# A two-block language-model layer stack on one core: one norm moved ahead of a weight slab, the first slab in halves, the last norm's products reordered

**Profiler page.** How to read it: one execution, slowest core, us unless ns; L and a number is a source line. 1 busy time by engine, 2 the same in 40 slices (tenths; PEclk the granted TensorE clock), 3 DMA queues, 4 the chain that set the end, 5 groups by cost and what they waited for, 6 DMA issues and landing times.

```text
span 1892.4 us, 25549 instructions
## 1 busy us (share of the span) xinstructions
PE 1873.7 (99%) x10800; PEld 1638.8 (87%) x10800; DVE 1462.4 (77%) x1173; ACT 1160.8 (61%) x956; POOL 29.3 (2%) x25
## 2 busy tenths in 40 slices
PE   9999999999999999999999999999999999999998
PEld 7999998899887998999888888888888888888886
DVE  6585877756665767644889889898898898988986
ACT  5455555535444544444777777777777776777775
POOL 0022000000000000010000000000000000000000
PEclk9999999999999999999999999999999999999999
DMA  9544465555553465542899999999999999999994
GB/s 314 156 142 149 164 211 190 188 179 178 178 178 132 157 200 179 181 152 90 305 377 357 364 334 353 374 371 370 329 355 380 366 364 346 338 379 373 365 369 161
DMA packets 253033, 503.81 MB, mean 266 GB/s; under 512 B 7744, under 2 KB 89792, under 8 KB 252400
## 3 DMA queue, kind: packets, MB, share of 16 engines
q1 hardware_dynamic: 252272, 499.41, 74.3%
q0 software_dynamic: 496, 2.56, 0.4%
q10 hardware_dynamic: 144, 0.12, 0.0%
HBM read 501.01 MB, written 1.05 MB: 265 GB/s over the span
## 4 chain that ended last, share of the span: by engine, by line
PE 92%; DVE 3%; ACT 2%; issue 1%; DMA 0%; SPq 0%; ACTq 0%; DVEq 0%
PE ps L1014 10%; PE ps L1016 10%; PE ps L1015 10%; PE ps L463 8%; PE ps L464 8%; PE ps L465 8%; PE ps L511 7%; PE ps L1035 5%; PE ps L1037 5%; PE ps L1036 5%; PE ps L513 3%; ACT w_hi L1158 1%; PE ps L816 1%; PE ps L815 1%; PE ps L817 1%
## 5 line engine op out<-in xcount | busy, mean ns | idle before, releaser
L1611 DVE TENSOR_TENSOR w_lo<-raw,w_hi 128x2048 fp32r<-128x2048 f32 x474 | 1084.4, 2293 | 313.3 <-ACT w_hi L1158 311.9
L1158 ACT ACTIVATE w_hi<-raw 128x2048 fp32r<-128x2048 f32 x474 | 907.7, 1917 | 565.4 <-PE ps L465 217.2
L1014 PE MATMUL ps<-w_hi,xg_hi 128*128 128x512 f32 x896 | 353.9, 395 | 1.8 <-DVE w_lo L1611 1.7
L1016 PE MATMUL ps<-w_hi,xg_lo 128*128 128x512 f32 x896 | 349.4, 390 | 0.0
L1015 PE MATMUL ps<-w_lo,xg_hi 128*128 128x512 f32 x896 | 349.1, 390 | 0.0
L511 PE MATMUL ps<-ht,w_hi 128*128 128x512 f32 x576 | 203.9, 399 | 0.1
L1014 PEld LDWEIGHTS ps<-w_hi,xg_hi 128*128 128x128 f32 x896 | 168.3, 188 | 38.6 <-issue 5.2
L1016 PEld LDWEIGHTS ps<-w_hi,xg_lo 128*128 128x128 f32 x896 | 168.2, 188 | 35.9
L1015 PEld LDWEIGHTS ps<-w_lo,xg_hi 128*128 128x128 f32 x896 | 168.5, 188 | 33.1
L463 PE MATMUL ps<-ht,w_hi 128*128 128x256 f32 x640 | 184.0, 288 | 0.3 <-DVE w_lo L1611 0.3
L464 PE MATMUL ps<-ht,w_hi 128*128 128x256 f32 x640 | 181.0, 283 | 0.0
(11 more groups left out here) (361 smaller groups left out, 2535.9 us busy)
## 6 DMA issues: line engine op xcount, KB each, us to landing
raw<-in_moe_w_gate SPq DMA_DIRECT2D x112, 1024.0 KB, 6.5
raw<-in_moe_w_up SPq DMA_DIRECT2D x112, 1024.0 KB, 6.8
raw<-in_moe_w_down SPq DMA_DIRECT2D x112, 1024.0 KB, 6.3
raw<-in_w_in SPq DMA_DIRECT2D x28, 1024.0 KB, 5.3
raw<-in_ret_w_in SPq DMA_DIRECT2D x24, 1024.0 KB, 5.0
raw<-in_w_gate_up SPq DMA_DIRECT2D x22, 1024.0 KB, 4.9
raw<-in_w_down SPq DMA_DIRECT2D x11, 1024.0 KB, 4.8
raw<-in_dense_w_gate SPq DMA_DIRECT2D x11, 1024.0 KB, 5.1
```

Of the source, the lines that this page charges most:

```text
L1014: pe.matmul(k.ps[:, bank, :], x_hi[:, i, own], hi[:, c, :], start=i == 0, stop=False)
L1016: mm = pe.matmul(k.ps[:, bank, :], x_lo[:, i, own], hi[:, c, :], start=False, stop=i == KD - 1)
L1158: act.activation(k.hi_slab(n), k.raw_slab(n), ACT.Copy).then_inc(k.sem["split_hi"], 1)
L1611: dve.tensor_tensor(k.lo_slab(n), k.raw_slab(n), k.hi_slab(n).bitcast(F32), ALU.subtract).then_inc(k.sem["split_lo"], 1)
```

**Old kernel.**

| what | value |
|---|---|
| median of 3 executions | 1893.83 us (1892.78 to 1894.43) |
| the profiled execution's own time | 1893.67 us |
| its span in the profile | 1892.4 us |
| PE busy | 1873.7 us, 99% of the span |
| DVE busy | 1462.4 us, 77% |
| ACT busy | 1160.8 us, 61% |
| granted TensorE clock, mean | 0.997 of full speed |
| one slab's `w_lo` on DVE (L1611) | 2293 ns, 474 of them |
| one slab's `w_hi` on ACT (L1158) | 1917 ns, 474 of them |
| chain that ended last | PE 92%, DVE 3%, ACT 2%, issue 1% |

**Task.**

```python
def rms_norm(x, g):
    return x * lax.rsqrt(jnp.mean(x * x, axis=-1, keepdims=True) + 1e-6) * g

# the beginning: h = rms_norm(x, norm1_g); u = h @ w_in          (w_in: 1024 x 7172)
# retention, 4 heads of 512 values, y = fwd + bwd of each head:
    mu = jnp.mean(y, axis=-1, keepdims=True)
    var = jnp.mean(jnp.square(y - mu), axis=-1, keepdims=True)
    yn = (y - mu) * lax.rsqrt(var + EPS) * gn_gain
    out = (jax.nn.silu(g) * yn) @ w_out                           # w_out: 2048 x 1024
# the end: after the experts' sum
    return rms_norm(h, final_norm)
```

**Change tried.** Three things are reordered, and no arithmetic is left out. First, the first slab of weights is loaded, rounded and subtracted in two halves, and PE begins its product when the first half is split. Second, in retention the norm of head 1 stands on DVE and ACT ahead of the split of the slab after it, no longer behind it. Third, at the end DVE multiplies each bank by the gain as soon as that bank's squares are formed; the factor of the rows comes afterwards in one product for each 128 rows, on DVE for the first and on ACT for the second. Two pairs of semaphores are also merged or dropped (the parts left out of the diff are such renames).

```diff
@@ -415,6 +415,9 @@
         if n >= NRAW:
             sync.wait_ge(k.sem["split_lo"], n - NRAW + 1)
         out = k.raw_slab(n).rearrange("p (k n) -> p k n", k=source.shape[1])
+        if n == 0:
+            sync.dma_start(out[:, 0:KD // 2, :], source[:, 0:KD // 2, :]).then_inc(k.sem["first_half_landed"], 16)
+            out, source = out[:, KD // 2:KD, :], source[:, KD // 2:KD, :]
         sync.dma_start(out, source).then_inc(k.raw_landed[n % NRAW], 16)
 
 
@@ -516,10 +519,16 @@
 
 def tensor_first_features(k, pe, bank, norm):
 
-    hi, lo = tensor_slab(k, pe)
+    if norm == NORM1:
+        pe.wait_ge(k.sem["first_half_lo"], 1)
+        hi, lo = k.hi_slab(0), k.lo_slab(0)
+    else:
+        hi, lo = tensor_slab(k, pe)
     hi, lo = (a.rearrange("p (k n) -> p k n", k=KD) for a in (hi, lo))
     clear_banks(k, pe, [bank])
     for i in range(0, KD, 2):
+        if norm == NORM1 and i == KD // 2:
+            tensor_slab(k, pe)
         for x, parts, ready in ((k.ht_hi, (hi, lo), "h_hi"), (k.ht_lo, (hi,), "h_lo")):
             pe.wait_ge(k.sem[ready], 4 * PARTS[norm] + i // 2 + 1)
             for c in range(2):
@@ -1155,8 +1164,16 @@
     act.wait_ge(k.raw_landed[n % NRAW], 16 * (n // NRAW + 1))
     if n >= NSPLIT:
         act.wait_ge(k.sem["slab_used"], n - NSPLIT + 1)
-    act.activation(k.hi_slab(n), k.raw_slab(n), ACT.Copy).then_inc(k.sem["split_hi"], 1)
+    c = slice(SLAB // 2 if n == 0 else 0, SLAB)
+    act.activation(k.hi_slab(n)[:, c], k.raw_slab(n)[:, c], ACT.Copy).then_inc(k.sem["split_hi"], 1)
     k.scalar_slab += 1
+
+
+def scalar_first_half(k, act):
+
+    c = slice(0, SLAB // 2)
+    act.wait_ge(k.sem["first_half_landed"], 16)
+    act.activation(k.hi_slab(0)[:, c], k.raw_slab(0)[:, c], ACT.Copy).then_inc(k.sem["first_half_hi"], 1)
 
 
 def scalar_split_to(k, act, last):
@@ -1210,13 +1227,15 @@
 def scalar_start(k, act):
 
     sem = k.sem
-    act.wait_ge(sem["eps_set"], 1)
+    act.wait_ge(sem["constants_set"], 2)
     scalar_table(k, act, ACT.Square)
     act.wait_ge(sem["params_landed"], 16)
     for b in range(4):
         act.wait_ge(sem["x_copied"], b + 1)
         scalar_operand(k, act, NORM1, b)
         if b == 1:
+            scalar_first_half(k, act)
+        if b == 2:
             scalar_split_to(k, act, 0)
     scalar_split_to(k, act, 1)
     for b in range(4):
@@ -1440,6 +1459,7 @@
                            scale=k.root[:, t:t + 1]).then_inc(sem["ret_silu"], 1)
         if h == NH - 1:
             high(0)
+            root(1)
         scalar_split_to(k, act, RET + 6 * h + 8)
         if h == 1:
             for e in range(NH):
@@ -1447,7 +1467,7 @@
                 act.activation(k.ret_decay[:, e, :, :], k.ret_decay[:, e, :, :], ACT.Exp).then_inc(sem["ret_decay"], 1)
 
     for h in range(NH):
-        if h + 1 < NH:
+        if 0 < h < NH - 1:
             root(h + 1)
         for i in range(2):
             scalar_split_to(k, act, RET_OUT + 2 * h + i + 2)
@@ -1583,10 +1603,12 @@
     for n in range(4):
         t, half = n % 2, n // 2
         act.wait_ge(sem["out_summed"], n + 1)
-        last = act.activation(k.out_squares[:, n, :], k.ps[:, LAST_BANK[t][half], :], ACT.Square, accum_out=k.small[:, 2 * t + half:2 * t + half + 1])
-    last.then_inc(sem["out_squared"], 1)
+        act.activation(k.out_squares[:, n, :], k.ps[:, LAST_BANK[t][half], :], ACT.Square,
+                       accum_out=k.small[:, 2 * t + half:2 * t + half + 1]).then_inc(sem["out_squared"], 1)
     act.wait_ge(sem["out_total"], 1)
     act.activation(k.root[:, :], k.small[:, 4:6], ACT.Sqrt, scale=1.0 / D, bias=k.eps[:, :]).then_inc(sem["rows_root"], 1)
+    act.wait_ge(sem["root_ready"], 5)
+    act.activation(k.out_rows[:, 1, :], k.out_rows[:, 1, :], ACT.Copy, scale=k.root[:, 1:2]).then_inc(sem["second_rows_ready"], 1)
 
 
 def scalar_program(k, act):
@@ -1608,8 +1630,16 @@
     if n >= end:
         return
     dve.wait_ge(k.sem["split_hi"], n + 1)
-    dve.tensor_tensor(k.lo_slab(n), k.raw_slab(n), k.hi_slab(n).bitcast(F32), ALU.subtract).then_inc(k.sem["split_lo"], 1)
+    c = slice(SLAB // 2 if n == 0 else 0, SLAB)
+    dve.tensor_tensor(k.lo_slab(n)[:, c], k.raw_slab(n)[:, c], k.hi_slab(n)[:, c].bitcast(F32), ALU.subtract).then_inc(k.sem["split_lo"], 1)
     k.vector_slab += 1
+
+
+def vector_first_half(k, dve):
+
+    c = slice(0, SLAB // 2)
+    dve.wait_ge(k.sem["first_half_hi"], 1)
+    dve.tensor_tensor(k.lo_slab(0)[:, c], k.raw_slab(0)[:, c], k.hi_slab(0)[:, c].bitcast(F32), ALU.subtract).then_inc(k.sem["first_half_lo"], 1)
 
 
 def vector_split_to(k, dve, last):
...
@@ -1707,6 +1737,8 @@
             dve.wait_ge(sem["x_copied"], b)
             vector_low(k, dve, NORM1, b - 1)
         if b == 2:
+            vector_first_half(k, dve)
+        if b == 3:
             vector_split_to(k, dve, 0)
     dve.wait_ge(sem["x_copied"], 4)
     vector_low(k, dve, NORM1, 3)
@@ -2053,6 +2085,7 @@
                 norm_values(0)
             if h == NH - 1 and c == 1:
                 low(0)
+                norm_values(1)
             vector_split_to(k, dve, RET + 6 * h + 7 + c)
             if h < 2:
                 exponents(2 * h + c)
@@ -2281,16 +2314,20 @@
         dve.wait_ge(sem["last_hi"], half + 1)
         dve.scalar_tensor_tensor(k.ye_lo[:, c], k.ps[:, 4 + half, :], k.slot_gate[:, :], k.ye_hi[:, c].bitcast(F32),
                                  ALU.mult, ALU.subtract).then_inc(sem["last_lo"], 1)
-    dve.wait_ge(sem["out_squared"], 1)
+
+    def times_gain(n):
+        t, c = n % 2, slice(n // 2 * 512, (n // 2 + 1) * 512)
+        dve.wait_ge(sem["out_squared"], n + 1)
+        dve.tensor_tensor(k.out_rows[:, t, c], k.ps[:, LAST_BANK[t][n // 2], :], k.last_gain[:, c], ALU.mult)
+
+    for n in range(3):
+        times_gain(n)
+    dve.wait_ge(sem["out_squared"], 4)
     of_halves = k.small[:, 0:4].rearrange("p (t h) -> p t h", t=TT)
     dve.tensor_reduce(k.small[:, 4:6], of_halves, AX.X, ALU.add).then_inc(sem["out_total"], 1)
+    times_gain(3)
     vector_root_rows(k, dve, 5)
-    for t in range(TT):
-        for half in range(2):
-            c = slice(half * 512, (half + 1) * 512)
-            last = dve.scalar_tensor_tensor(k.out_rows[:, t, c], k.ps[:, LAST_BANK[t][half], :], k.root[:, t:t + 1],
-                                            k.last_gain[:, c], ALU.mult, ALU.mult)
-        last.then_inc(sem["out_ready"], 1)
+    dve.tensor_scalar(k.out_rows[:, 0, :], k.out_rows[:, 0, :], k.root[:, 0:1], None, ALU.mult).then_inc(sem["out_ready"], 1)
 
 
 def vector_program(k, dve):
@@ -2310,7 +2347,7 @@
 
     stored = k.sem["stored"]
     for t in range(TT):
-        sync.wait_ge(k.sem["out_ready"], t + 1)
+        sync.wait_ge(k.sem[("out_ready", "second_rows_ready")[t]], 1)
         sync.dma_start(out[0, t * P:(t + 1) * P, :], k.out_rows[:, t, :]).then_inc(stored, 16)
     sync.wait_ge(stored, 16 * TT)
 
```

More of the change, by code:

```diff
@@ L568, in tensor_start @@
     sem, ps = k.sem, k.ps
-    pe.wait_ge(sem["zero_set"], 1)
+    pe.wait_ge(sem["constants_set"], 1)
     keep_busy(k, pe, 7, 12)
@@ L1695, in vector_start @@
     sem = k.sem
-    dve.memset(k.zero[:, :], 0.0).then_inc(sem["zero_set"], 1)
+    dve.memset(k.zero[:, :], 0.0).then_inc(sem["constants_set"], 1)
     dve.memset(k.eps[:, :], EPS)
-    dve.memset(k.eps_square[:, :], EPS * EPS).then_inc(sem["eps_set"], 1)
+    dve.memset(k.eps_square[:, :], EPS * EPS).then_inc(sem["constants_set"], 1)
     dve.wait_ge(sem["params_landed"], 16)
@@ L1701, in vector_start @@
     dve.tensor_tensor(w_dt, w_dt, k.param("norm1", 0, KD).unsqueeze(2).to_broadcast([P, KD, NH]), ALU.mult).then_inc(sem["w_dt_scaled"], 1)
-    dve.tensor_tensor(k.param("mix0", 0, KD), k.param("mix0", 0, KD), k.param("final1", 0, KD), ALU.mult).then_inc(sem["gain_joined"], 1)
+    dve.tensor_tensor(k.param("mix0", 0, KD), k.param("mix0", 0, KD), k.param("final1", 0, KD), ALU.mult)
     for b in range(4):
```

**Outcome.** About level: a run takes 0.30% less time than it did.

The changed kernel took 1887.89 us (median of 7 executions) beside 1894.43 us for the kernel before (7 executions): ratio 0.9970, 95% interval 0.9959 to 0.9981, that is 5.7 us faster by the ratio, with 3.6 to 7.8 us possible. Compared once more on another occasion, it took 1888.55 us beside 1894.33 us: ratio 0.9974, interval 0.9964 to 0.9984.

The account below looks back on a forecast made before the run. TensorE, busy 99% of the span, was taken as the bound, so only its waits and the tail counted. 2.66 + 0.2 + 0.1 = about 2.9 us gave 1890.9 us, range 1889.7 to 1892.0.

Parts of the forecast that it names:

- Retention: Before head 1's transposes: TensorE's whole wait for the norm goes, 2.66 us, and nothing is given back.
- the way to a slower kernel: Retention: held-back slab split reaches TensorE, costs 5.3, gives back 2.66, end 1896.5 us; over 0.2% slower: chance 0.02.
- The start: Before the first product: 20 matmuls on zeros end unchanged at 15.62, so only the 0.20 us wait goes.
- The tail: After the last matmul: first store's issue sets the end, 0.3 us later to 0.3 earlier, likeliest 0.1 us earlier.

**Why the prediction was partly right and its time wrong.**

The main cause of the measured gain is the norm of head 1 put ahead of a slab's split in retention. TensorE waited 2.66 us for that norm; with this part alone the kernel took 1888.82 us beside 1893.80 us (ratio 0.9981, 0.9971 to 0.9990), and in its trace the wait is gone and the piece around it is 2.88 us shorter. The first slab in halves alone took 1893.02 us and the last norm's products alone 1892.87 us, beside the same 1893.80 us; the interval of each (0.9984 to 1.0004) includes no change. The prediction added 2.66 us for that wait, 0.2 us for the start and 0.1 us for the tail (2.96 us, which it wrote as about 2.9), to 1890.9 us; the change measured 5.7 us faster by the ratio, and to a gain of over 0.2%, which came about, it had given a chance of 0.16.

- **Retention, forecast 2.66 us with nothing given back: right.** The piece from head 1's values to head 2's went from 18.69 to 15.81 us, 2.88 less; the extra 0.2 is overlap between neighbouring matmuls, which the wait had cut. The slab pushed behind the norm was split at 601.9 and first used at 610.43, so the way to a slower kernel that the prediction feared (TensorE held up by that slab, 1896.5 us) didn't come about.

- **The start, forecast 0.2 us: the step that failed.** It said that TensorE's 20 matmuls on zeros ahead of the first product run from 10.62 to 15.62 whatever the change does, so that a slab split earlier brings only the 0.20 us wait behind them. That length belonged to one execution, in which the clock stood at 0.56 to 0.58 between 8 and 12 us and x came late. With only the norm moved and with only the last norm's products reordered, where the start is unchanged, the zeros end at 13.34 and 13.40, and TensorE then waits 1.6 us for the first slab's split. There the split is the bound and the first slab in halves does shorten it: first product at 13.8 instead of 14.95, and 0.85 us left at the second slab. With the halves and 8 more zeros it went back to 15.08, so the zeros are a floor, but one at 13.8 and not at 15.6.

- **The tail, forecast 0.1 us: mechanism right, size off.** The first store's issue sets nearly all of the end: from it to the end of the span it is 3.97 us before and 3.89 after, although the second store was issued 6.70 us after the tail's first matmul before and 5.34 after. So the 1.4 us by which the second half is ready earlier (the prediction had 1.1) brought less than 0.1 us of its own. But the gain product in front of the reciprocal delayed that by only 0.2 us and not 0.5 (3.95 us after the tail's first matmul instead of 3.74), since VectorE (DVE) would have waited 0.36 us there for ScalarE's root, and the product fills that time. And the product over 1024 columns took 0.75 us, where the two of 512 needed until 1.44 us after their start. (1.44 - 0.75) - 0.21 = 0.5 us; measured 4.92 to 4.94 instead of 5.38 us. The Trainium skill, "VectorE: DVE Perf Modes", section "The perf-mode tier table", has a float32 `tensor_scalar` that reads SBUF at twice the rate of a float32 `tensor_tensor`. The traces agree: 753 ns for this product of 1024 columns with a scalar, 692 ns for retention's product of two SBUF tensors of 512 columns.

- **What the sum left out, and what stays open.** The parts that the traces show are 2.88 + 0.85 + 0.54 (the tail, to the span's end) = 4.3 us. That is 1.3 us more than forecast, and it lies within both measured intervals (3.6 to 7.8 and 3.0 to 6.8 us), so no further term is shown to be needed. Two things could make up the rest to 5.7 and 4.9 us, the two measured ratios, and neither is shown to. The first is the clock. Of the eight traces (the kernel before, the changed one twice, and five variants with parts of the change or with filler matmuls), four keep the 2.66 us wait idle, and in two of them the granted clock fell to 0.50 right behind it, at a price of 1.57 and 2.73 us on that piece. In four traces where the wait is gone or filled with matmuls it never fell there. Over the four that is 4.30 / 4 = 1.1 us on average, an estimate. That the falls follow from the idleness is not shown: two of four against none of four comes by chance alone about once in five times (6 in 28), and filling the wait with matmuls while keeping its length gave 1893.16 us beside 1894.33 us (ratio 0.9995, 0.9986 to 1.0004), which neither shows nor excludes 1.1 us. The second is the pace of the matmuls in the two feed-forward parts, which differed between executions by 1.7 us in each part, whatever the kernel (last section). It was the same in the profiles before and after, but the timed executions may have drawn it unevenly.

The range (1889.7 to 1892.0 us) was too narrow: it was built around the waits of one execution, while single executions of the kernel before went from 1892.78 to 1897.12 us.

**What to carry to other kernels.**

When the engine that bounds the kernel waits for a chain on another engine, look for work on that other engine that isn't wanted soon, and put the chain ahead of it: 2.9 us here, with nothing given back, because the slab that it passed was first used 8.5 us after its split. Before a row is taken as a floor, look at the granted clock beside it: a run of filler matmuls took 5.00 us in one execution and under 4.5 in others. A product by a per-row factor that need not read PSUM can be split off the end of a norm, but count the store that comes first, not the half that is ready first.

**What the runs showed of the hardware that was not expected.**

One kernel's executions differ by where the clock falls. Behind the 2.4 us wait near 185 us it fell in five of the eight traces, behind the 2.66 us wait near 601 in two of four that have it, and near 890 in seven of eight, from 1.00 to 0.50 each time. So two single profiles can hide 1.5 us of a change, as they did here: the spans before and after differ by 3.3 us, less than the 4.3 us that the parts of the change are worth, with a fall behind the wait near 185 in the one after alone. What decides whether the clock falls there was not found.

The matmuls of the two feed-forward parts had two paces at the same clock, whatever the kernel. In the profiles of the kernel before and after, and in the run with the norm alone, by groups (busy, mean ns of one):

```profile
L511 PE MATMUL ps<-ht,w_hi 128*128 128x512 f32 x576 | 203.9, 399 | 0.1
```

```profile
L514 PE MATMUL ps<-ht,w_hi 128*128 128x512 f32 x576 | 203.9, 399 | 0.1
```

```profile
L511 PE MATMUL ps<-ht,w_hi 128*128 128x512 f32 x576 | 200.5, 394 | 0.1
```

For the first feed-forward part alone, the first of these matmuls starts at 278.0 and the last at 379.7 us in the kernel before (101.7 us), and at 277.2 and 377.2 us (100.0 us) in the run with 28 zeros, whose code is the same there. In the eight traces the first part took 101.7 us in five and 100.0 us in three, the second 101.7 us in three and 100.0 us in five; so one execution can differ from the next by 3.4 us by this alone, more than the whole forecast. What sets the pace was not found. Both parts were fast in the profiled executions with 28 zeros (1891.04 us, median 1893.31) and with the norm alone (1888.17 us, median 1888.82), which may be why they lie below their medians.
